# Modulation in the turned form: the shift put into the bank first, the row scaled by two engines

**Profile.** One profiled execution on the slowest core, in us unless ns is written; L12 is line 12 of the kernel. 1 busy time (PEld: TensorE's weight loads), 2 busy tenths in 40 slices (PEclk: granted clock), 3 DMA queues, 4 the chain that ended last, 5 costly groups with the idle time before them and its releaser, 6 DMA issues.

```text
span 718.0 us, 9323 instructions
## 1 busy us (share of the span) xinstructions
PE 691.1 (96%) x3572; PEld 569.0 (79%) x3572; DVE 527.1 (73%) x813; ACT 368.2 (51%) x616; POOL 58.9 (8%) x95
## 2 busy tenths in 40 slices
PE   8999999999999999999999979999989999999996
PEld 8777777677777888888988858898768888887885
DVE  5866667757787879787778686776987877765854
ACT  6554556566436454545545446564445656543542
POOL 1271101200002000000000030000110000000000
PEclk9999999999999999999999999999999999999998
DMA  8969732233556897785867758753555555448441
GB/s 299 315 211 319 255 105 90 89 118 118 176 177 235 295 314 264 234 298 185 286 235 264 263 148 300 232 203 118 177 168 177 182 177 183 170 175 318 160 167 59
DMA packets 78828, 148.20 MB, mean 206 GB/s; under 512 B 3516, under 2 KB 14064, under 8 KB 78656
## 3 DMA queue, kind: packets, MB, share of 16 engines
q1 hardware_dynamic: 76480, 142.85, 57.9%
q0 software_dynamic: 1744, 4.58, 2.2%
q10 hardware_dynamic: 560, 0.18, 0.1%
HBM read 146.55 MB, written 1.05 MB: 206 GB/s over the span
## 4 chain that ended last, share of the span: by engine, by line
PE 68%; DVE 12%; ACT 4%; issue 2%; DMA 1%; POOL 1%; ACTq 0%; DVEq 0%
PE bank L491 17%; PE bank L493 16%; PE bank L492 16%; PE bank L519 7%; DVE weights_low L1839 5%; PE bank L521 4%; ACT weights_high L1181 2%; PE bank L543 2%; DVE ada_acc L2162 1%; DVE uT L1860 1%; ACT rows_c_d L1395 1%; PE bank L1001 1%; PE bank L981 1%; DMA raw_weights<-in_w_ff 1%; PE bank L784 1%
## 5 line engine op out<-in xcount | busy, mean ns | idle before, releaser
L1839 DVE TENSOR_TENSOR weights_low<-raw_weights,weights_high 128x1024 fp32r<-128x1024 f32 (+4 forms) x222 | 258.4, 1183 | 111.5 <-ACT weights_high L1181 109.6
L1181 ACT ACTIVATE weights_high<-raw_weights 128x1024 fp32r<-128x1024 f32 (+4 forms) x222 | 223.8, 1021 | 160.8 <-PE bank L493 116.6
L491 PE MATMUL bank<-weights_high,uT 128*128 128x512 f32 (+4 forms) x560 | 218.5, 390 | 10.2 <-DVE uT L1860 6.1
L493 PE MATMUL bank<-weights_low,uT 128*128 128x512 f32 (+4 forms) x560 | 210.7, 376 | 0.0
L492 PE MATMUL bank<-weights_high,uT 128*128 128x512 f32 (+4 forms) x560 | 210.2, 375 | 0.0
L491 PEld LDWEIGHTS bank<-weights_high,uT 128*128 128x128 f32 x560 | 105.3, 188 | 34.4 <-issue 12.5
L493 PEld LDWEIGHTS bank<-weights_low,uT 128*128 128x128 f32 x560 | 105.2, 188 | 19.3
L492 PEld LDWEIGHTS bank<-weights_high,uT 128*128 128x128 f32 x560 | 105.6, 188 | 15.7
L491 PE MATMUL bank<-weights_high,hidden_high 128*128 128x512 f32 x216 | 84.6, 392 | 0.7 <-DVE weights_low L1839 0.4
L493 PE MATMUL bank<-weights_low,hidden_high 128*128 128x512 f32 x216 | 84.1, 389 | 0.0
L492 PE MATMUL bank<-weights_high,hidden_low 128*128 128x512 f32 x216 | 84.1, 389 | 0.0
(11 more groups left out here) (279 smaller groups left out, 627.6 us busy)
## 6 DMA issues: line engine op xcount, KB each, us to landing
raw_weights<-in_w_ff SPq DMA_DIRECT2D x32, 1024.0 KB, 5.4
raw_weights<-in_w_in SPq DMA_DIRECT2D x24, 1024.0 KB, 5.8
raw_weights<-in_w_ada SPq DMA_DIRECT2D x24, 1024.0 KB, 7.3
raw_weights<-in_w_gate SPq DMA_DIRECT2D x10, 1024.0 KB, 5.9
raw_weights<-in_w_up SPq DMA_DIRECT2D x10, 1024.0 KB, 5.2
raw_weights<-in_w_down SPq DMA_DIRECT2D x10, 1024.0 KB, 5.6
raw_weights<-in_w_out SPq DMA_DIRECT2D x8, 1024.0 KB, 5.1
raw_weights<-in_w_in SPq DMA_DIRECT2D x4, 528.0 KB, 5.6
```

Of the source, the lines that this page charges most:

```text
L491: te.matmul(dst, xh, wh, start=u["opens"] and j == 0, stop=False)
L493: last = te.matmul(dst, xh, wl, start=False, stop=u["closes"] and j == u["kn"] - 1)
L1181: sc.activation(high[:, at, 0:u["kn"] * u["n"]].rearrange("p (k n) -> p k n", k=u["kn"]), W.view(u["slab"])[:, u["at"]:u["at"] + u["kn"], ...
L1839: v.tensor_tensor(l, W.view(u["slab"])[:, u["at"]:u["at"] + u["kn"], :], h.bitcast(F32), ALU.subtract).then_inc(unit_low, 1)
```

**Old kernel.**

- median of 3 runs (range): 720.5 us (720.35 to 721.25)
- profiled execution, its time and its span: 719.31 us, 718.0 us
- busy share of the span, PE / DVE / ACT / POOL: 96% / 73% / 51% / 8%
- granted TensorE clock: 0.997
- L1839, VectorE, low part of a unit of weights: 222 times, mean 1183 ns
- L1181, ScalarE, high part of a unit of weights: 222 times, mean 1021 ns
- L2575, VectorE, scale and shift of 128x512, two of them: 1.42 us
- L2556, L2557, L2566, VectorE, 128x512 each: 0.68, 0.69, 0.69 us
- weight load of a turned 128x128 block of xn (L543) / of a plain f32 matmul (L981): 140 / 190 ns

**Task.**

```python
def _rmsnorm(x, g):
    return x * lax.rsqrt(jnp.mean(x * x, axis=-1, keepdims=True) + 1e-6) * g

def _modulate(h, shift, scale):
    return h * (1 + scale[:, None, :]) + shift[:, None, :]

def first_block(...):
    ...
    h = h + swiglu(u, w_gate, w_up, w_down)
    return rms_norm(h, final_norm_g)

def second_block(x, c, ...):
    mod = silu(c) @ w_ada + b_ada                 # 1024 x 6144
    sh1, sc1, gt1, sh2, sc2, gt2 = jnp.split(mod, 6, axis=-1)
    h = _modulate(_rmsnorm(x, g_mix), sh1, sc1)   # feeds the mixer, first product q2
    x = x + gt1 * _mixer(h, ...)                  # ends with the product w_out2
    h = _modulate(_rmsnorm(x, g_ffn), sh2, sc2)   # feeds ff1
    x = x + gt2 * (square(relu(h @ w_ff1)) @ w_ff2)
    return _rmsnorm(x, g_final)
```

**Change tried.** The shift is no longer added in the row form. Its halves are summed by matmuls with weights and ones exchanged, so that the sum comes out with the columns on the partitions (8 matmuls of 128 columns instead of 2 of 512). ScalarE copies that form into the bank which the turned row will fill, and TensorE adds the row to it with plain matmuls against the identity instead of transposes. The row needs only a scaling by one factor: ScalarE scales the first half and VectorE the second. Ahead of q2 one factor for both norms comes from the sums directly, so the reciprocal and one product fall away. On VectorE the split of the first turned half now stands ahead of the addition of tile 1, and one low part of weights stands between the variance and the scaling. On ScalarE the splits of tile 0 stand between the high parts.

```diff
@@ ada_sum (TensorE)
                 pe.wait_ge(ada_low_done, i)
+                if i in SHIFTS:
+                    for m in range(4):
+                        for part in range(2):
+                            last = te.matmul(bank.ap[:, tile(m)], ada_hl[:, part, tile(m)], ones_r[:, :],
+                                             start=part == m == 0, stop=part == 1, skip_group_check=True)
+                    filled(key, last)
+                    return
...
+            def turn_onto_shift(key, t, h, kind, scaled, n_set):
+                bank = fill_next(key, kind)
+                pe.wait_ge(shift_set, n_set)
+                pe.wait_ge(scaled, t + 1)
+                for i in range(4):
+                    last = te.matmul(bank.ap[:, tile(i)], xn[:, t, h * BANK + i * P:h * BANK + (i + 1) * P], ident,
+                                     start=False, stop=True, skip_group_check=True)
+                filled(key, last)
+
             def turn_mix2(t, h):
-                pe.wait_ge(mix2_in, 2 * t + h + 1)
-                turn_rows(("mix2", t, h), xn, t, h)
+                turn_onto_shift(("mix2", t, h), t, h, "aux", mix2_scaled[h], 2 * t + h + 1)
...
@@ ScalarE
+            def set_shift(key, row, h):
+                f = fills[key]
+                act.wait_ge(f.emptied, f.free_at)
+                sc.activation(f.ap[:, :], row[:, half(h)], ACT.Copy).then_inc(shift_set, 1)
+
+            def first_scaled(t, col, n_power, gained, n_gained, signal):
+                act.wait_ge(gained, n_gained)
+                act.wait_ge(inverse_rms, n_power)
+                y = xn[:, t, half(0)]
+                sc.activation(y, y, ACT.Copy, scale=col).then_inc(signal, 1)
...
             chunk = walk_less_one("w_out2_1", highs)
+            for h in range(2):
+                set_shift(("ffn2", 0, h), row_e, h)
             advance(chunk, 4)
             square_out2(1, 0)
-            finish(chunk)
+            advance(chunk, 1)
+            scale_ffn2(0)
             split_ffn2(0, 0)
+            advance(chunk, 1)
             split_ffn2(0, 1)
+            finish(chunk)
             square_out2(1, 1)
             highs()
+            for h in range(2):
+                set_shift(("ffn2", 1, h), row_e, h)
...
@@ VectorE
-                own(v.reciprocal(q[:, 1:2], r[:, 0:1]))
-                v.tensor_scalar(r[:, 1:2], q[:, 0:1], q[:, 1:2], NORM_EPS, ALU.mult, ALU.add).then_inc(variances, 1)
+                v.scalar_tensor_tensor(r[:, 1:2], r[:, 0:1], NORM_EPS, q[:, 0:1], ALU.mult, ALU.add).then_inc(variances, 1)
                 n_variances[0] += 1
                 both_gained(t, 1)
+
+            def second_scaled(t, col, signal):
                 dve.wait_ge(inverse_rms, n_variances[0])
-                own(v.tensor_tensor(q[:, 0:1], r[:, 0:1], r[:, 1:2], ALU.mult))
-                dve.wait_ge(both_gains, 2 * NT if t else 2 + NT - 1)
-                for h in range(2):
-                    y = xn[:, t, half(h)]
-                    v.scalar_tensor_tensor(y, y, q[:, 0:1], row_c[:, half(h)], ALU.mult, ALU.add).then_inc(mix2_in, 1)
+                y = xn[:, t, half(1)]
+                v.tensor_scalar(y, y, col, None, ALU.mult).then_inc(signal, 1)
...
             chunk = walk_to_boundary("w_out2_1")
             advance(chunk, 4)
             out2_added(1, 0)
-            modulated(0)
-            finish(chunk)
+            out2_variance(0)
+            advance(chunk, 1)
+            scale_ffn2(0)
+            split_u(("ffn2", 0, 0), 0, 0)
+            finish(chunk)
+            lows()
             out2_added(1, 1)
-            split_u(("ffn2", 0, 0), 0, 0)
-            lows()
             split_u(("ffn2", 0, 1), 0, 4)
             lows(2)
...
```

More of the change, by code:

```diff
@@ L53, in __init__ @@
         self.emptied, self.taken = bank.emptied, None
+        self.free_at = 0
 class WeightPlan:
@@ L387, in build @@
         gate_logs, head_squares = sem("gate_logs_done"), sem("head_squares_done")
-        right_copied = sem("right_half_copied")
+        right_copied, shift_set = sem("right_half_copied"), sem("turned_shift_set")
         sources_half, hidden2_high = sem("cmp_sources_first_half"), sem("hidden2_high_done")
@@ L402, in build @@
         both_gains, ffn2_gained = sem("both_gains_applied"), sem("ffn2_gained")
-        mix2_in, x_new, gates_biased = sem("mixer2_input_done"), sem("new_x_done"), sem("gates_biased")
+        x_new, gates_biased = sem("new_x_done"), sem("gates_biased")
         gates_padded, scans_done, cols_made = sem("gates_padded"), sem("scans_done"), sem("gate_columns_made")
         weighed = sem("scores_weighed")
-        pooled_low, heads_gated, ffn2_in = sem("pooled_low_done"), sem("heads_gated"), sem("ffn2_input_done")
+        pooled_low, heads_gated = sem("pooled_low_done"), sem("heads_gated")
+        mix2_scaled = [sem(f"mixer2_input_scaled{h}") for h in range(2)]
+        ffn2_scaled = [sem(f"ffn2_input_scaled{h}") for h in range(2)]
         hidden2_made, hidden2_low = sem("hidden2_made"), sem("hidden2_low_done")
@@ L441, in build @@
              ("dk", 1), ("nq", 0), ("nq", 1)])}
+        SHIFTS = (0, 1, 6, 7)
         MLSTM = [(h, d) for h in range(H2) for d in range(2)]
@@ L455, in fill @@
                 fills[key] = Fill(bank)
+                fills[key].free_at = bank.empties - 1
                 fills[key].taken = bank.empties
@@ L857, in ada_sum @@
                     pe.wait_ge(ada_rows, KD)
-                    filled(key, te.matmul(bank.ap[:, :], ones, ada_acc[:, 0, :], start=True, stop=True))
+                    for m in range(4):
+                        last = te.matmul(bank.ap[:, tile(m)], ada_acc[:, 0, tile(m)], ones, start=m == 0, stop=m == 3,
+                                         skip_group_check=True)
+                    filled(key, last)
                     return
                 pe.wait_ge(ada_low_done, i)
+                if i in SHIFTS:
+                    for m in range(4):
+                        for part in range(2):
[3 more added lines that the diff above has]
+                    return
                 te.matmul(bank.ap[:, :], ones_r[:, :], ada_hl[:, 0, :], start=True, stop=False)
@@ L915, in tensor_program @@
             chunk = products("down1", hid_h, hid_l, hidden_inputs, pairs[1])
-            advance(chunk, 19)
+            advance(chunk, 16)
             ada_sum(7)
             finish(chunk)
+            def turn_onto_shift(key, t, h, kind, scaled, n_set):
[5 more added lines that the diff above has]
+                                     start=False, stop=True, skip_group_check=True)
+                filled(key, last)
             def turn_mix2(t, h):
-                pe.wait_ge(mix2_in, 2 * t + h + 1)
-                turn_rows(("mix2", t, h), xn, t, h)
+                turn_onto_shift(("mix2", t, h), t, h, "aux", mix2_scaled[h], 2 * t + h + 1)
             def mix2_inputs(g, t):
@@ L1085, in turn_gated @@
             def turn_gated(t):
+                key = ("heads", t, 0)
                 pe.wait_ge(heads_gated, H2 * (t + 1))
-                turn_rows(("heads", t, 0), hm, t, 0)
+                bank = fill_next(key, "tr")
+                for i in range(H2):
+                    last = te.matmul(bank.ap[:, tile(i)], hm[:, t, tile(i)], ident, start=i == 0, stop=i == H2 - 1,
+                                     is_transpose=True, skip_group_check=True)
+                filled(key, last)
             chunk = products("w_out2_0", uT_h, uT_l, out2_inputs, pairs[0])
@@ L1099, in turn_ffn2 @@
             def turn_ffn2(t, h):
-                pe.wait_ge(ffn2_in, 2 * t + h + 1)
-                turn_rows(("ffn2", t, h), xn, t, h)
+                turn_onto_shift(("ffn2", t, h), t, h, "tr", ffn2_scaled[h], 2 * NT + 2 * t + h + 1)
             def ffn2_inputs(g, t):
@@ L1552, in split_mix2, with scale_mix2 @@
                 split_high(("mix2", t, h), input_part(uT_h, t, 4 * h))
+            def scale_mix2(t):
+                first_scaled(t, two_r[t][:, 1:2], 2 * NT + t + 1, both_gains, 2, mix2_scaled[0])
             chunk = walk_less_one("down1", highs)
@@ L1556, in scalar_program @@
             ada_high(7)
-            advance(chunk, 6)
-            square_down(1, 0)
-            ada_copy(7, row_e)
+            set_shift(("mix2", 0, 0), row_c, 0)
+            advance(chunk, 4)
+            ada_copy(7, row_e)
+            set_shift(("mix2", 0, 1), row_c, 1)
+            advance(chunk, 2)
+            square_down(1, 0)
+            advance(chunk, 1)
+            scale_mix2(0)
+            split_mix2(0, 0)
+            advance(chunk, 1)
+            split_mix2(0, 1)
             finish(chunk)
-            split_mix2(0, 0)
-            split_mix2(0, 1)
             square_down(1, 1)
             highs()
+            for h in range(2):
+                set_shift(("mix2", 1, h), row_c, h)
             def qk_copy(name, t):
@@ L1583, in scalar_program @@
             advance(chunk, 3)
+            scale_mix2(1)
             split_mix2(1, 0)
```

(45 more changed lines are left out.)

**Forecast.** TensorE was taken to bound the kernel at 96% of the span, with VectorE's order deciding its waits at the boundaries. Terms +1.2 - 0.3 + 1.0 = 1.9 us, less some slack, gave 722.2 us, range 719.6 to 724.0.

**Effect.** The kernel now needs 0.95% more time.

The kernel after took 727.2 us (median of six runs, 724.95 to 729.21) against 720.42 us before (719.16 to 721.25). The ratio is 1.0095, with a 95% interval from 1.0082 to 1.0108: 0.95% slower, about 6.8 us. The profiled execution took 727.23 us, with a span of 725.9 us.

What follows compares the result with a forecast made beforehand.

Steps and rivals of the forecast that it cites:

- the price of the turned blocks: 32 turned blocks on TensorE: weight loads of 190 instead of 140 ns, up to 0.05 us each, mostly hidden.
- the net price of the new order and the lighter arithmetic at the two boundaries: Ahead of ff1_0 and q2: 1.2 us lost at the first, about 0.3 us gained at the second.
- TensorE waits for VectorE at the boundaries, and VectorE's order decides: Ahead of q2 TensorE waits 2.34 and 2.33 us, ahead of ff1_0 2.16 and 1.02 us; VectorE runs almost without gap.
- ff1_0 starts 1.1 us earlier: At ff1_0 VectorE splits the first turned half at 528.6 instead of 529.64, so ff1_0 starts about 1.1 us earlier.
- Tile 1's turn ahead of ff1_0 is 1.2 us later: Ahead of ff1_0, tile 1's turn starts near 537.1 instead of 535.92, after VectorE idles until 528.6: 1.2 us lost.
- Ahead of q2 the turn of tile 1 stays where it is, and 0.3 us are won behind it: Ahead of q2, shorter additions and two dropped operations leave the turn at 424.00; what follows gains about 0.3 us.
- A turned block costs up to 0.05 us more, for a longer weight load, mostly hidden: On TensorE, each of 32 turned blocks loads weights in 190 instead of 140 ns, mostly hidden in waits.
- Three sums, 0.3 us each: On TensorE, three of the sums take eight small matmuls for two, perhaps 0.3 us more each.
- The way to the other side, weight parts early enough for the third unit: Third unit doesn't wait, earlier starts at both boundaries stay (1.1 and 1.3 us): 717.8 us; faster by over 0.2%: 0.18.

Runs made afterwards that it cites:

- the first four experiments: Plain turns alone and turned sums alone in the kernel before; the kernel after with transposes and with the old order: ratios 1.0038, 1.0020, 1.0052, 1.0044.

**Why the prediction was right in its direction and wrong in its size.**

The forecast was 722.2 us (719.6 to 724.0), 1.7 us slower than before; the kernel after took 727.2 us, 6.8 us slower. The steps that failed are the price of the turned blocks (put at almost nothing, 2.7 us when tried alone) and the net price of the new order and the lighter arithmetic at the two boundaries (put at 0.9 us, 2.3 to 2.7 us by the runs).

The main cause of the loss of 0.95% is the order at the two boundaries, above all VectorE's: it now waits for the turned half and splits it ahead of tile 1's addition. With the order of both engines taken back and all else kept, the kernel ran at 1.0044 of the time before instead of 1.0095; the order put alone into the kernel before gave 1.0044. The second cause is the plain float32 turn, which leaves two matmul records for one: alone in the kernel before it gave 1.0038, and with transposes in its place the kernel after fell to 1.0052. The third is the turned sum: 1.0020 alone. The order taken from the two kernels with and without it (0.0051), the plain turns (0.0038) and the sums (0.0020) make 0.0109, 0.0014 more than the 0.0095 measured. The rest, about 1 us of gain, would be the scaling in two halves and the single factor; ahead of q2 the kernel after with the old order had tile 1's turn 9.01 us behind tile 0's, against 10.14 us before. That arithmetic was not tried by itself, and the intervals are as wide as the rest is.

- **TensorE waits for VectorE at the boundaries, and VectorE's order decides: right.** The prediction saw VectorE finish its scaling and stand idle for 1.9 us until the turned half can be split; the profile after shows 2.25 us ahead of ff1_0 and 2.10 us ahead of q2. It saw the third unit of ff1_0 wait for its low part; that wait was 2.09 us. With VectorE's split put back behind the addition both that wait and VectorE's idle time ahead of the split (0.66 us left) went.
- **ff1_0 starts 1.1 us earlier: right in kind, smaller, and worth nothing.** It started 2.63 us behind the turn instead of 3.19 us, 0.6 us earlier. With the old order it started at 3.09 us and the kernel was 3.7 us faster. The start of a product is no gain if its third unit has to wait for the engine that made the start possible.
- **Tile 1's turn ahead of ff1_0 is 1.2 us later: right in kind, too small.** It was 10.47 us behind tile 0's turn instead of 8.64 us, 1.8 us later. The estimate let VectorE split 1.3 us behind the turn's start, as with transposes; with plain turns it split at 1.79 us, since the first bank came to ScalarE 1.09 us behind the start and not 0.63 us.
- **Ahead of q2 the turn of tile 1 stays where it is, and 0.3 us are won behind it: this step failed.** Measured from tile 0's turn it came at 10.76 us instead of 10.14 us, and with the old order of both engines at 9.01 us. The reordering therefore takes about 1.7 us from what the lighter arithmetic would have given, and the prediction had netted this to nothing. The term of the order and the lighter arithmetic together was +0.9 us in the sum (1.2 lost ahead of ff1_0, 0.3 won ahead of q2). What is left of the 0.0095 without the plain turns and the sums is 0.0032 to 0.0037, 2.3 to 2.7 us; the order by itself cost 3.2 us (alone) to 3.7 us (taken out of the kernel after).
- **A turned block costs up to 0.05 us more, for a longer weight load, mostly hidden: this step failed most.** The prediction compared weight loads, and so took one call for one matmul in both forms. Eight calls leave 16 records and take 1.95 us, where eight transposes leave 8 and take 1.03 us: 0.12 us more for each block. The trace before had shown it: the first float32 sum, one call at L858, stands in its groups of matmuls with two records. Four of the eight banks (tile 1's) lie on the path at about 0.5 us each, at most 2.0 us, and 2.7 us were measured with the plain turns alone in the kernel before. By the Trainium skill's "TensorE: Matmul & The Clock Gate", section "Terms", the transpose mode of the array is four times faster for float32; the trace agrees that the mode is faster, and shows a factor of 1.9 in time and of two in records at 128 columns. The group of that one call, in the kernel before:

```profile
L858 PE MATMUL bank<-ada_acc,ones 128*128 128x512 f32 x2 | 1.0, 592 | 0.0
```

- **Three sums, 0.3 us each: too small.** Eight matmuls of 128 columns hold TensorE for 0.84 us where two of 512 held it for 0.46 us, and the sums alone cost 1.4 us in all (0.5 to 2.4 us by the interval).
- **The way to the other side, weight parts early enough for the third unit, did not come.** The order puts two of the four low parts ahead of tile 1's addition, and the third unit needs the third.

The clock doesn't explain the 6.8 us, but its part isn't nothing, and it blurs the shares of the three causes. In the profiled execution of the kernel after, the granted clock was 0.87 and 0.79 from 535 to 545 us, right behind the wait of 2.09 us, and there the 512-column matmuls followed each other every 0.43 us instead of every 0.23 us, the lower level of 1.2 GHz. From tile 1's turn to the start of ff1's turned loop it took 9.30 us, where the kernel after with the old order took 8.70 us at full clock: about 0.6 us. The six runs after had a mean granted clock of 0.9953, and 18 runs of the kernel before, taken beside the first four experiments, had 0.9954. This mean also holds the last microseconds, in which TensorE is idle and the granted clock falls as well (to 0.54 behind 715 us in the profile before), so it can't exclude a part of that size.

The profiles of the three changes made alone (turned sums, plain turns, new order) have a low stretch that the profile before doesn't have, from 425 to 430 us. From tile 1's turn to the turn of q_k, behind it, it took 5.64 us before, 6.58 us with the turned sums and 6.66 us with the order; with the plain turns it took 7.63 us, against 5.99 us with plain turns at full clock (the kernel after with the old order). So the low clock took about 0.9, 1.6 and 1.0 us (sums, plain turns, order). An estimate from these figures: when ff1's turned loop starts, the three profiles are 2.4, 3.1 and 3.3 us behind the kernel before (sums, plain turns, order), and 1.5, 1.5 and 2.3 us without the low clock. The kernel after is 6.4 us behind, or 5.8 us. The order taken out of it is worth 3.8 us of that, so it stays the main cause; whether the plain turns cost more than the sums is open. Whether the timed runs have the same low stretches, and whether the changes bring them on, no run shows.

**What to carry to other kernels.**

Where an engine prepares both the input and the weights of the next product, putting the input first starts the product early and starves its third step: follow that engine's queue until the product's last buffer is filled, and let it do what is ready (here the addition of the other tile) while the turn and the other engine's split run. An addition folded into a float32 turn makes it a plain matmul, and the price is to be read from the number of records and their spacing for that very form, not from the weight load. A turned sum may stream the same number of columns, and yet eight small matmuls hold TensorE nearly twice as long as two large ones.

**What the runs showed of the hardware that was not expected.**

The turned loop of ff1 (448 matmuls without a wait) ran at one of two levels, steady over its whole length, with the granted clock at 1.00 in both. The group rows of the kernel before, and then of the kernel after:

```profile
L519 PE MATMUL bank<-uT,weights_high 128*128 128x512 f32 x224 | 78.0, 395 | 0.0
L521 PE MATMUL bank<-uT,weights_low 128*128 128x256 f32 x224 | 62.1, 277 | 0.0
```

```profile
L526 PE MATMUL bank<-uT,weights_high 128*128 128x512 f32 x224 | 79.4, 399 | 0.0
L528 PE MATMUL bank<-uT,weights_low 128*128 128x256 f32 x224 | 62.9, 281 | 0.0
```

The slower level, 399 and 281 ns, was also in the profiles with plain turns alone, with turned sums alone and with the old order; the faster one in those with transposes, with VectorE's old order and with the order alone. From the first to the last matmul it makes 79.7 us instead of 78.3 us. What sets it is open: each kernel has one profile, and nothing in that loop was changed. Two profiled spans can therefore differ by 1.4 us for this alone. The ratios above go by the timed runs, which may hold the same difference: the 18 runs of the kernel before beside the first four experiments lie from 718.87 to 719.44 us (ten) and from 720.03 to 721.49 us (eight). That this loop parts them isn't shown.

The stretch from 425 to 430 us at the boundary of q2, in the kernel before and then with the new order alone:

```profile
425.00:430.00 5.00, 4.67 (x26) 3.69 (x24) 3.68 (x7) 2.18 (x5) 0.00 (x0) 1.00 0.31 113
```

```profile
425.00:430.00 5.00, 5.00 (x19) 4.15 (x20) 3.89 (x6) 1.68 (x3) 0.29 (x1) 0.66 0.36 134
```

Behind TensorE's waits at this boundary the granted clock from 425 to 430 us was 0.66 with plain turns alone, with turned sums alone and with the order alone, 0.74 with transposes in the kernel after, and 1.00 in the profiles of before, of after and of both kernels with VectorE's split behind the addition again. The wait of TensorE just ahead of tile 1's turn was 1.95 to 2.83 us in all eight; the longest, 2.83 us, was followed by 1.00 and one of 2.12 us by 0.74. So the length of this wait alone doesn't tell which level follows.
